# A hybrid attention and recurrence layer on eight cores: the list scheduler gets new latencies and new priorities

## What was changed

No operation, shape, buffer or dependency is changed. What is changed is the scheduler's picture of the chip and the priorities that it is given. One latency per producing engine becomes one per pair of engines; the time an engine is held by an operation differs from the time its result is ready by a small offset (BACK); a DMA takes another lead and trail per queue, another bandwidth (420 for 323 GB/s), no extra 4 us for the accumulating loads and the stores behind them, no trail for a store, and 524,288 bytes for a weight block where 613,000 were counted; operations of a DMA issued by GpSimd that wait for something start 0.5 us later. The table J, which had 34 entries, has 143, up to 340 units either way. The numbers that the scheduler does not simulate (durations of compute operations, stage bases KA to KE) stay.

```diff
-        "J": {"N1.2": -60, "F3.3": -68, "B3.3": 0, "D0.0": 15, "F3.2": 55, "C3.0": -2, "A2.0": -1, "F1.3": 30, "A3.0": 1, "B0.4": 1, "A1.0": 1, "C3.3": 4, "D1.1": 15, "A0.2": -8, "N0.1": -8, "B3.6": -15, "C1.0": 4, "E3.1": -30, "F2.0": 7, "E2.0": -59, "E3.3": 15, "B0.2": 15, "F1.2": -8, "F2.1": 61, "B3.11": 2, "N1.1": -8, "C2.3": -8, "N3.0": 1, "N3.3": -30, "B3.7": 15, "D2.1": -30, "F0.0": 2, "N1.0": -15, "D3.0": 1}}
+        "J": {"A0": 67.9, "A0.0": -35, "A0.1": -4.2, "A0.3": 97.9, "A1.0": -37, "A1.1": -13.6, "A2.0": -3.4, "A2.1":
+              25.9, "A2.2": -57.1, "A2.3": -10, "A3.0": 69.3, "A3.1": 38.6, "A3.2": 35.5, "A3.3": 22.6, "B0.0": -2.2,
+              "B0.1": -37.6, "B0.10": 36.1, "B0.11": 32.3, "B0.12": 49.4, "B0.13": 40.1, "B0.2": -1, "B0.3": 3.8,
+              "B0.4": -5.7, "B0.6": -10, "B0.7": 4.5, "B0.8": -2.6, "B0.9": 39.3, "B1.0": 43.7, "B1.1": 35.2, "B1.10":
+              39.7, "B1.11": 34, "B1.12": 42.7, "B1.13": 36.5, "B1.2": 11.8, "B1.3": -118.6, "B1.4": 47.5, "B1.5":
+              31.3, "B1.6": 21.4, "B1.7": 26.7, "B1.8": 34.1, "B1.9": 45.7, "B2.0": 11.5, "B2.1": 43.5, "B2.10": 92.7,
+              "B2.11": 32, "B2.12": 45.4, "B2.13": 66.5, "B2.2": 53.1, "B2.3": 46.5, "B2.5": 25.2, "B2.6": 53.8,
+              "B2.7": 34.4, "B2.8": 74.7, "B2.9": 72.9, "B3.0": 208.2, "B3.1": -12.8, "B3.10": 293.6, "B3.11": 153.4,
+              "B3.12": 236, "B3.13": 270.5, "B3.2": 212.2, "B3.3": 42.2, "B3.4": 216.1, "B3.5": -128.3, "B3.6": 331.6,
+              "B3.7": 224.1, "B3.8": 226.8, "B3.9": 205.8, "C0.0": -45.4, "C0.1": -339.6, "C0.2": -166.3, "C0.3":
+              -11.3, "C1.0": 48.6, "C1.1": -12.1, "C1.2": -15, "C1.3": 2, "C2.0": -2.1, "C2.1": -0.9, "C2.2": -0.9,
+              "C2.3": 37.5, "C3.0": -323.4, "C3.1": -254.8, "C3.2": -31.2, "C3.3": -32.7, "D0.0": 13, "D0.1": -17.7,
+              "D1.0": 1.8, "D1.1": 3.5, "D2.0": 1.7, "D2.1": 91.8, "D3.0": -33, "D3.1": -33.7, "E0.0": -117.3, "E0.1":
+              68, "E0.2": -13.7, "E0.3": -22.4, "E1.0": 0.6, "E1.1": 3.8, "E1.2": 129.5, "E1.3": 0.4, "E2.0": -69.2,
+              "E2.1": -91.2, "E2.2": -95.3, "E2.3": -55, "E3.0": 0.6, "E3.1": -48.8, "E3.2": -65.9, "E3.3": 0.6,
+              "F0.1": -86.2, "F0.2": -57.5, "F0.3": -225.8, "F1.0": -18.7, "F1.1": -35.2, "F1.2": -94.2, "F1.3":
+              -239.4, "F2.0": 84.1, "F2.1": -0.8, "F2.2": 9.8, "F2.3": -73, "F3.0": -307.2, "F3.1": -110, "F3.2":
+              -180.2, "F3.3": -113.6, "G0": 96.2, "G1": 143.1, "N0.0": 97, "N0.1": -14.2, "N0.2": 80, "N0.3": 88.3,
+              "N1.0": -21.2, "N1.1": 96.5, "N1.3": 16.8, "N2.0": -2, "N2.1": 46.1, "N2.2": 33.8, "N2.3": -17.8, "N3.0":
+              64.9, "N3.1": -115.4, "N3.2": -74.2, "N3.3": -60, "U0": -144.3, "U1": 76.1, "none": 7.6}}
...
-BW = 323e3
+BW = 420e3
-LAT = {"pe": 0.12, "act": 0.15, "dve": 0.12, "pool": 0.20, "sp": 0.1}
+LAT = {"pe": {"pe": 0.0, "act": 0.26, "dve": 0.27, "pool": 0.32, "sp": 0.3},
+       "act": {"pe": 0.2, "act": 0.09, "dve": 0.1, "pool": 0.17, "sp": 0.1},
+       "dve": {"pe": 0.15, "act": 0.1, "dve": 0.08, "pool": 0.145, "sp": 0.07},
+       "pool": {"pe": 0.15, "act": 0.095, "dve": 0.105, "pool": 0.12, "sp": 0.07}}
+BACK = {"pe": 0.0, "act": 0.1, "dve": 0.04, "pool": -0.08, "sp": 0.0}
+DLAT = {"sp": (0.9, 1.35), "act": (0.9, 1.35), "pool": (1.7, 1.35)}
...
-                f = p.fin
-                if p.is_dma:
-                    f += 0.1
-                elif p.eng != e:
-                    f += LAT[p.eng]
-                elif e != "pe":
-                    f += 0.06
+                f = p.fin + (0.1 if p.is_dma else LAT[p.eng][e])
                 if f > t:
                     t = f
+            if o.is_dma and e == "pool" and t > 0:
+                t += 0.5
             return t
...
-                x0 = max(issue + 0.8, bus[q])
-                need = o.nbytes / BW * (TUNE["LS"] if x0 > 30 else 1.0)
+                lead, trail = DLAT[e]
+                x0 = max(issue + lead, bus[q])
+                need = o.nbytes / BW
...
-                o.fin = bus[q] + 1.3 + (TUNE["LX"] if o.slot[0] in ("xa", "x1o") else 0.0)
+                o.fin = bus[q] + (0.0 if o.is_store else trail)
             else:
                 o.fin = st + dur
-                free[e] = o.fin
+                free[e] = o.fin - BACK[e]
...
-            dma("pool", win[:, fc, :, :], win_d[fc], 613000, [xbuf(0, 0)[1]], [("win", fc)], -50 + n,
+            dma("pool", win[:, fc, :, :], win_d[fc], 524288, [xbuf(0, 0)[1]], [("win", fc)], -50 + n,
```

More of the change, by code:

```diff
@@ L51, in __init__ @@
         self.deps, self.groups = set(), []
-        self.is_dma, self.slot, self.nbytes = False, None, 0
+        self.is_dma, self.is_store, self.slot, self.nbytes = False, False, None, 0
         self.eng, self.done, self.tload = None, False, None
@@ L64, in __init__ @@
         self.ng = 0
-        self.stg = self.sub = None
+        self.stg, self.sub = None, "none"
     def group(self, nb):
@@ L98, in op @@
             o.is_dma, o.nbytes, o.slot = True, dma, slot
+            o.is_store = slot[0] in ("x1o", "xoo") or slot[:-1] in ("scraw", "screw")
         lw, rd = self.lw, self.rd
@@ L366, in schedule @@
                         vheld[0] -= g.nb
-                    tend = max([ops[i].fin + LAT[ops[i].eng] for i in g.members if ops[i].eng != "pe"], default=0.0)
+                    tend = max([ops[i].fin + LAT[ops[i].eng]["pe"] for i in g.members if ops[i].eng != "pe"], default=0.0)
                     for x in range(g.bank, g.bank + g.nb):
@@ L1203, in build_nc @@
                     if int(TUNE["WD"][0] + i * TUNE["WD"][1]) == cpi:
-                        dma("pool", wdn[i][:], wdn_d[:, i, :], 613000, ["uT%d" % cpi], ["wdn%d" % i],
+                        dma("pool", wdn[i][:], wdn_d[:, i, :], 524288, ["uT%d" % cpi], ["wdn%d" % i],
                             FK + 10 * step - 2, ("wdn", i))
```

## The program it belongs to

```python
h = rmsnorm(x, norm_mix_pre)
q, k, v, lx, lg = split(h @ w_in)                    # 1024 -> 512+128+128+512+512
attn = sliding_window_attention(q, k, v, sinks)      # 8 heads of 64, window 128, ALiBi, sinks
lx = causal_dwconv(lx, lru_conv_w, lru_conv_b)       # width 4
lru = rg_lru(lx, ...) * gelu(lg)                     # h_t = a_t h_(t-1) + sqrt(1 - a_t^2) (i_t x_t)
merged = concat(rmsnorm(attn), rmsnorm(lru))
x = x + rmsnorm(merged @ w_out, norm_mix_post)
f = rmsnorm(x, norm_ffn_pre) @ w_up                  # 1024 -> 5632
gate, val = split(causal_dwconv(f, ...))             # width 3
x = x + rmsnorm((gelu(gate) * val) @ w_down, norm_ffn_post)
```

## Where the time went without the edit

| | before |
|---|---|
| median of 3 runs, us (lowest to highest) | 731.14 (730.08 to 731.97) |
| profiled execution, slowest core, us | 729.0 (cores 724.2 to 729.0) |
| PE busy, us (share) | 686.2 (94%) |
| VectorE (DVE) busy, us | 439.5 (60%) |
| ScalarE (ACT) busy, us | 385.2 (53%) |
| GpSimd (POOL) busy, us | 322.5 (44%) |
| ScalarE table loads | 19, together 24.4 us |

### Its profile

The page is one execution under the profiler, slowest core; times in us unless marked ns, Lnnn a source line. Parts: engine busy times, 40 slices in busy tenths (PEclk is TensorE's granted clock), DMA queues, the critical chain, the costliest instruction groups (busy, mean ns, idle before and its releaser), DMA issues.

```text
span 729.0 us, 10728 instructions; the slowest of 8 cores (724.2 to 729.0 us)
## 1 busy us (share of the span) xinstructions
PE 686.2 (94%) x3689; PEld 319.9 (44%) x3689; DVE 439.5 (60%) x474; ACT 385.2 (53%) x540; POOL 322.5 (44%) x426
## 2 busy tenths in 40 slices
PE   6889789888997998999999999999999999999996
PEld 2644334443443444444444444444444444444442
DVE  3766958966976667877777721115777777751112
ACT  4587989789599466645545511114454554531112
POOL 7142876854722654555645421113445445431111
PEclk9999999999999999999999999999999999999999
DMA  8967477526208558778999634345534444303334
GB/s 162 214 166 243 119 169 162 148 59 145 87 2 147 110 121 187 129 117 134 142 149 155 114 57 51 45 56 82 87 64 80 87 91 84 59 1 50 52 48 83
DMA packets 32871, 77.62 MB, mean 106 GB/s; under 512 B 11441, under 2 KB 11569, under 8 KB 32818
## 3 DMA queue, kind: packets, MB, share of 16 engines
q0 software_dynamic: 16992, 52.17, 44.5%
q1 hardware_dynamic: 15232, 23.95, 10.9%
q10 hardware_dynamic: 594, 0.82, 0.5%
HBM read 88.72 MB, written 18.87 MB: 148 GB/s over the span
## 4 chain that ended last, share of the span: by engine, by line
PE 74%; POOL 6%; DMA 6%; issue 6%; DVE 5%; ACT 2%; DVEq 0%; POOLq 0%; ACTq 0%; SPq 0%
PE ps L540 73%; DMA win<-w_in_r 2%; POOL stats L513 2%; DMA ye_104<-w_out_r 1%; POOL stats L510 1%; DMA ye_105<-x 1%; PE ps L545 1%; DMA ye_103<-w_out_r 1%; DVE ye_103 L520 1%; DMA xt_78<-x 1%; POOL wob L510 0%; DVE xcb_71 L513 0%; POOL xt_79 L513 0%; DVE thx_114 L513 0%; DVE ct_86 L520 0%
## 5 line engine op out<-in xcount | busy, mean ns | idle before, releaser
L520 DVE SCALAR_TENSOR_TENSOR T_124<-ps,pp,T_124 128x1023 f32<-128x1023 f32 x88 | 112.7, 1281 | 36.7 <-ACT T_124 L500 17.6
L520 DVE SCALAR_TENSOR_TENSOR T_125<-ps,pp,T_125 128x1023 f32<-128x1023 f32 x88 | 112.8, 1282 | 34.5 <-ACT T_125 L500 16.9
L500 ACT ACTIVATE T_124<-ps,pp 128x1024 f32<-128x1024 f32 x44 | 53.0, 1204 | 71.4 <-PE ps L540 71.4
L500 ACT ACTIVATE T_125<-ps,pp 128x1024 f32<-128x1024 f32 x44 | 52.9, 1203 | 68.5 <-PE ps L540 68.5
L510 POOL TENSOR_SCALAR stats<-stats 128x1 f32<-128x1 f32 (+1 forms) x68 | 25.0, 368 | 119.5 <-ACT yf_174 L500 17.4
L540 PE MATMUL ps<-hT_76,win 128*128 128x512 bf16 (+1 forms) x248 | 51.9, 362 | 4.0 <-DMA win<-w_in_r 2.2
L540 PE MATMUL ps<-hT_77,win 128*128 128x512 bf16 x208 | 49.4, 380 | 2.6 <-DVE stats L510 1.0
L513 POOL TENSOR_TENSOR stats<-stats,nhalf 128x1 f32<-128x1 f32 (+1 forms) x63 | 45.7, 727 | 7.2 <-POOL stats L510 0.2
L540 PEld LDWEIGHTS ps<-hT_76,win 128*128 128x128 bf16 x248 | 24.6, 102 | 25.5 <-issue 7.6
L540 PE MATMUL ps<-wob,lruT 128*128 128x512 bf16 x128 | 30.8, 384 | 2.4 <-DVE ye_105 L520 1.0
L540 PE MATMUL ps<-h2T_63,wu_121 128*128 128x512 bf16 x128 | 30.2, 379 | 0.5 <-DVE ye_103 L520 0.5
(11 more groups left out here) (409 smaller groups left out, 1502.5 us busy)
## 6 DMA issues: line engine op xcount, KB each, us to landing
wu_121<-w_up_r POOLq DMA_DIRECT2D x15, 512.0 KB, 7.6
wu_122<-w_up_r POOLq DMA_DIRECT2D x15, 512.0 KB, 7.5
wu_123<-w_up_r POOLq DMA_DIRECT2D x14, 512.0 KB, 6.3
win<-w_in_r POOLq DMA_DIRECT2D x14, 256.0 KB, 20.8
ye_103<-x POOLq DMA_DIRECT2D x7, 512.0 KB, 6.5
ye_104<-x POOLq DMA_DIRECT2D x6, 512.0 KB, 6.4
out<-ye_103 SPq DMA_DIRECT2D x6, 512.0 KB, 5.1
out<-ye_104 SPq DMA_DIRECT2D x5, 512.0 KB, 4.3
```

Of the source, the lines that this page charges most:

```text
L500: return e.activation(**kw)
L520: return P.op({"dve": (dur, lambda e: e.scalar_tensor_tensor(out=_v(out), in0=_v(in0), scalar=scalar, in1=_v(in1), op0=op0, op1=op1), lock ...
```

## Forecast, written ahead of the run

The prediction took TensorE to bound the kernel, but only from 304 us on; 731.1 us less 7 us of idle time and 1 us of clock gave 723 us, between 714 and 734 us.

## On the chip

The kernel needs nearly the same time, 0.46% less.

The changed kernel took 727.64 us (median of 4 runs, 725.86 to 728.92) against 730.76 us (730.08 to 731.97) of the kernel before: a ratio of 0.9954, 95% interval 0.9934 to 0.9974. It is faster, by 3.1 us, where 8 us were forecast. A second batch gave 727.06 against 730.50 us (0.9947, 0.9929 to 0.9964).

What follows compares the result with a forecast made beforehand.

Steps and rivals of the forecast that it cites:

- That TensorE bounds the kernel after 304 us: From 304 to 722 us TensorE is busy for 417.5 of 418 us, so no order can shorten that part.
- only the first 304 us can give anything: In the first 304 us, where mixing stages alternate between engines, TensorE is idle for about 35.5 us that reordering can change.
- The idle time recovered: First 304 us: of some 29 us of thinly spread TensorE idle time, a quarter, about 7 us, comes back.
- The clock, forecast to give back 1 us: From 220 to 240 us the granted clock falls to 0.91, costing about 1.5 us; 1 us was expected back.
- Latencies by pair of engines should place handovers better: First 304 us: latencies by engine pair improve handovers between engines, helping recover idle time; no size of its own.
- The feared wait for the first up-projection weights: Before the up projection: late weight loads add 5 to 10 us of idle TensorE, for 737 us; slower side 0.17.

## Review

### Why the direction was right and the size too large

**Main cause, shown.** The new order takes about 6 us of idle time from TensorE, nearly all between 160 and 240 us, and a part of it is paid back in clock: the same matmuls then keep TensorE busy for 1 to 3 us longer, because half-clock stretches come up elsewhere. Neither half of the change does it alone. With the new latencies and the old priorities the kernel took 748.0 us, 2.4% slower than the kernel before (ratio 1.0242, 1.0203 to 1.0282); the new priorities with the old latencies took 743.3 us (ratio 1.0188, 1.0158 to 1.0218); both together took 727.1 us. About 18 us lost by the new latencies are more than paid back by the new priorities, worth about 21 us on top of them, and 3.1 to 3.4 us remain.

**That TensorE bounds the kernel after 304 us and only the first 304 us can give anything: right.** After that point PE is busy for 114.0 of 114 us in the stretch to 418 us, as before. From 160 to 240 us PE is busy for 78.9 us of 80 instead of 69.9 us on the slowest cores, and for 78.7 instead of 69.8 us in the mean of the eight.

**The idle time recovered, forecast as a quarter of 29 us, 7 us: nearly right, by a rough rule.** On the slowest cores of the profiled executions the idle time of TensorE fell from 42.8 to 36.4 us, by 6.4 us; in the mean of the cores whose matmuls are all recorded it fell from 41.8 to 35.9 us (35.3 in a second profiled execution). It is a difference of larger parts: 8.9 us more busy time from 160 to 240 us, but 3.4 us less in the first 80 us, which the forecast took as hardly open to any order. The share of a quarter rested on nothing in the profile, and that it fitted is luck.

**The clock, forecast to give back 1 us: wrong, in its sign.** This is the step that failed. The forecast counted the one stretch with a low clock that it had looked at, on one core (0.91 from 220 to 240 us), as lost time that would come back. It did: that stretch now runs at 1.00. But an order that removes one set of gaps leaves others, and the clock falls behind those. In the mean of the eight cores the clock was 0.970 from 80 to 160 us, where it had been 1.000, 0.971 from 240 to 304 us, where it had been 1.000, and 0.938 in the first 80 us, where it had been 0.961. The same matmuls kept PE busy for 687.9 us instead of 686.2 us on the slowest cores, and for 686.5 us (688.1 in a second execution) instead of 685.2 us in the mean of the fully recorded ones: 1.3 to 2.8 us lost where 1 us was to be gained. Over the runs of the second batch the granted clock, averaged over the eight cores, was 0.9855 against 0.9886. That the gaps are what lowers it is shown by taking two of them away: with the wait at 281 us repaired the clock from 240 to 304 us rose to 0.994, and with the meetings of VectorE and GpSimd repaired the one from 80 to 160 us rose to 0.989.

So 6.4 us of idle time less became 4.7 us of span in the profiled execution. The rest of the way to 3.1 us is the metric: the mean of the eight cores fell by 4.2 us in the second batch, the slowest core's time by 3.4 us, and the forecast had no term for that.

**"Latencies by pair of engines should place handovers better": wrong as a reason.** The kernel with the new latencies and the old priorities, 748.0 us, refutes it. More than half of its loss is clock again: TensorE was busy for 695.4 us instead of 685.2 us with the same matmuls, and idle for 50.4 us instead of 41.8 us. Its ScalarE loaded activation tables 27 times (34.6 us) where the kernel before did so 19 times (24.4 us) and the changed one 21 times. Whether those loads are what made it slow, or only one sign of an order that nobody searched for, was not tried. A greedy scheduler is not smooth in its inputs: other numbers, even if they are nearer to the chip, can give a worse order.

**The feared wait for the first up-projection weights: it did not come.** From 220 to 240 us, where the up projection begins, TensorE is idle for 1.0 us. A wait of that family came 40 us later: a load that accumulates x was issued 0.6 us behind a weight load on GpSimd's queue, its reader started 12.7 us after the issue, and TensorE stood for 4.0 us at 281 us. With the weight load behind it the reader started after 6.95 us. The time fell only from 727.1 to 725.8 us, since behind the repaired wait stood a meeting of VectorE and GpSimd that the changed kernel had all along: the four cores that have it were idle for another 2.7 to 3.1 us there, the four that do not were not.

**What the trace shows of the gap between simulation and chip.** The scheduler promised 20.0 us (713.7 to 693.8 us) and the chip gave 3.4 us. It lets marked operations of VectorE and GpSimd take turns in its simulation but emits no wait for it. On core 1 of the changed kernel three VectorE operations met a GpSimd product and took 2.7, 3.5 and 3.9 us instead of 0.74, 1.28 and 1.28 us. Real waits at these three places brought the time from 727.06 to 724.65 us, and the mean of the cores from 722.1 to 718.0 us. With the weight load moved as well, and two early weight blocks in the order of use, it took 723.05 us, not clear of the three waits alone; 7 of 8 cores then still had one unrepaired meeting, with 2.3 to 3.2 us of idle TensorE behind it.

**What stays open.** These repairs explain some 4 us of the 16.6 us that were promised and did not come. A fourth real wait is the next thing to try. Another candidate is the first batch of loads: on core 5 the block of x that chunk 1 waits for landed 22.6 us after its issue, and the simulation has 15.2 us; TensorE is busy for 3.4 us less in the first 80 us than before. It was not tried alone. Why the old table loses 18 us with the new latencies is open too, beyond its split into idle time and clock and the count of table loads.

### What to carry to other kernels

When an order comes from a search, undo the model and the searched numbers separately: the table belonged to its latencies, and either half alone cost 1.9 to 2.4%. Compare a scheduler's own ends only within one set of latencies (22.6 us promised and about 21 us measured with the new set; a loss of 17.3 us told and 13.2 us measured with the old one), never across two. A repair that gives less than its wait may have laid bare the next wait: compare the cores that have it with those that do not. And whatever the simulation serialises without a semaphore, such as turns at a port or the order on a DMA queue, should be forced where the slack is small, or looked for in the trace, since drifted times bring it back.

In a forecast for a reordering, take idle time and clock apart, and don't book a low clock as a gain because its stretch is mended: the half clock moved from one stretch to others here, and the mean clock fell from 0.989 to 0.986.

### What the runs showed of the hardware that was not expected

A VectorE operation that overlaps a GpSimd product of 128 x 1024 can wait even when its own record starts first. VectorE (two operations) and GpSimd, kernel after, core 1:

```profile
250.38 5.08 DVE L542 SCALAR_TENSOR_TENSOR h2b<-ye,stats,gbc 128x1024 bf16<-128x1024 f32 x2
```

```profile
250.14 0.65 POOL L571 DMA_DIRECT2D wu<-w_up_r  x1
250.81 2.36 POOL L535 TENSOR_TENSOR uT<-T 128x1024 bf16<-128x1024 f32 x1
```

The two operations take 5.08 us instead of 2.47 us (what they took once GpSimd's product waited for them), though VectorE's first starts 0.43 us ahead of the product, which has its usual length. The opposite case stands in the same trace, 42 us later:

```profile
292.39 1.27 DVE L542 SCALAR_TENSOR_TENSOR h2b<-ye,stats,gbc 128x1024 bf16<-128x1024 f32 x1
```

```profile
292.62 3.27 POOL L535 TENSOR_TENSOR uT<-T 128x1024 bf16<-128x1024 f32 x1 [0.67 <-DVE T L542]
```

Here VectorE starts 0.23 us ahead and keeps its usual length, and the GpSimd product pays (3.27 instead of 2.36 us). The Trainium skill, "SBUF — State Buffer", section "SBUF: two separate sides", says that whoever starts first holds the shared pair and the other waits: the rows at 292 us agree with it, those at 250 us do not as they stand. What differs is that GpSimd was idle before 292.62 us, while at 250.38 us it was in the middle of issuing a weight load and went on to the product without a pause (and at 142.29 us, in the meeting shown further up, in the middle of an operation of 0.20 us that reads SBUF). So GpSimd may have held the pair already. No run tries this, and other records, in which VectorE keeps its 1.28 us while GpSimd is issuing a load (at 131.74 us), show that it is not the whole rule.

A load of 512 KB that accumulates in SBUF had its reader start 6.95 us after the issue, and 12.7 us when one weight load of 1 MB in HBM stood 0.6 us ahead of it on the same queue.
